# A decoder layer on eight cores: x and the first two weight slabs loaded as fp32 and cast on the chip

### What is the reference?

```python
p = jnp.einsum('bsd,dc->bsc', x, w_in[l])
ua, va, za, xb, cb, bb, zb, ga, gb = jnp.split(p, splits, axis=-1)
ya = chunked_sgu(ua, va, ln_v_g[l], ln_v_b[l], w_s[l], b_s[l]) * jax.nn.silu(za)
yb = short_gated_conv(xb, cb, bb, conv_w[l], conv_b[l]) * jax.nn.silu(zb)
merged = (gate_a * jnp.einsum('bse,ed->bsd', ya, w_oa[l])
          + gate_b * jnp.einsum('bse,ed->bsd', yb, w_ob[l]))
out = jnp.einsum('bsd,de->bse', merged, w_out[l])
x = layer_norm(DN_ALPHA * x + out, ln_g[l], ln_b[l])
```

### Which lines change?

The ten first loads (two slabs and eight pairs of x) are issued by SP as plain fp32 transfers, two halves each, into four staging buffers of 2x8 KB per partition. Those lie in x-sum slots that are written later. ScalarE casts the first half of each, VectorE the second, into the places where the casting loads put them before. The first two casts stand ahead of everything on both engines, the others at items 2, 4, 6, 10, 14, 18, 22 and 26 of their programs. SP issues load n once cast n-4 is done. Its three small loads come after the fourth load, and its stores after all ten. GpSimd keeps the remaining slabs; slab 2 is issued once x pair 1 is cast. Three setup tiles move, and the x sums wait for all of x.

```diff
--- before.py
+++ after.py
@@ -177,10 +177,28 @@
     STAT = view(ST_O, 2048, F32)
     XHALO = view(XH_O, 64, BF16, "p (k t) -> p k t", k=KC)
 
-    S_WSF = view(16384, 4096, F32, "p (h t) -> p h t", h=8)
-    S_WSF2 = view(16384, 4096, F32)
-    S_BS = view(20480, 4096, F32, "p (h t) -> p h t", h=8)
-    S_ONE = view(24576, 512, F32)
+    S_WSF = view(XB + 49152, 4096, F32, "p (h t) -> p h t", h=8)
+    S_WSF2 = view(XB + 49152, 4096, F32)
+    S_BS = view(XB + 53248, 4096, F32, "p (h t) -> p h t", h=8)
+    S_ONE = view(T_O + 30720, 512, F32)
+
+
+    RAW32 = [[view(o + i * 8192, 8192, F32) for i in range(2)] for o in (16384, 32768, XB + 16384, XB + 32768)]
+
+    FIRST = [("w", 0), ("x", 0), ("w", 1)] + [("x", i) for i in range(1, 8)]
+
+    def cast_dst(n, i):
+        kind, m = FIRST[n]
+        if kind == "w":
+            return RAW[m][:, i * 2048:(i + 1) * 2048]
+        tp, j, half = m // 4, m // 2 % 2, m % 2
+        return xplain(tp, i, j).rearrange("p (k t) -> p k t", k=8)[:, :, half * 256:(half + 1) * 256]
+
+    def cast_src(n, i):
+        return RAW32[n % 4][i] if FIRST[n][0] == "w" else RAW32[n % 4][i].rearrange("p (k t) -> p k t", k=8)
+
+    def raw_count(w): return 16 * (w // 3 + w % 3 // 2)
+    def cast_sem(n): return s_cw[FIRST[n][1]] if FIRST[n][0] == "w" else s_x[FIRST[n][1]]
     NHALF = STAT[:, 128:136]
     EPS_AP = STAT[:, 144:145]
 
@@ -217,6 +235,8 @@
     s_wsd = nc.alloc_semaphore("s_wsd")
     s_bsd = nc.alloc_semaphore("s_bsd")
     s_xh = nc.alloc_semaphore("s_xh")
+    s_cw = [nc.alloc_semaphore("s_cw%d" % i) for i in range(2)]
+    s_in = [[nc.alloc_semaphore("s_in%d_%d" % (b, i)) for i in range(2)] for b in range(4)]
     s_x = [nc.alloc_semaphore("s_x%d" % i) for i in range(8)]
     s_raw = [nc.alloc_semaphore("s_raw%d" % i) for i in range(3)]
     s_v = nc.alloc_semaphore("s_v")
@@ -276,7 +296,7 @@
 
     def run_pe(e):
         def raw(w):
-            e.wait_ge(s_raw[w % 3], 16 * (w // 3 + 1))
+            e.wait_ge(*((s_cw[w], 16) if w < 2 else (s_raw[w % 3], raw_count(w))))
 
 
         def product(out, lhs, rhs, more=False):
@@ -436,6 +456,11 @@
                          bias=pp_convb(2 * j + c), scale=pp_convw(2, 2 * j + c)).then_inc(s_tm, 1)
 
 
+        def cast(n):
+            e.wait_ge(s_in[n % 4][0], 16 * (n // 4 + 1))
+            e.activation(out=cast_dst(n, 0), in_=cast_src(n, 0), func=AF.Copy).then_inc(cast_sem(n), 8 if FIRST[n][0] == "w" else 16)
+
+
         def load_y(br, tp, q, at):
             if at == 0:
                 e.wait_ge(s_ys, 16 * (16 * br + 14 + tp + 1))
@@ -443,7 +468,13 @@
             e.wait_ge(s_q, 7 * q + at + 1)
             e.dma_start(out=XR[br][b], in_=y_d[br * 2 + tp][:, b]).then_inc(s_yb[br][b], 16)
 
+        for n in range(2):
+            cast(n)
         for n in range(128):
+            if n in (2, 4):
+                cast(2 + n // 4)
+            elif n % 4 == 2 and n // 4 + 3 < 10:
+                cast(n // 4 + 3)
             e.wait_ge(s_v, n + 1)
             if n >= 12:
                 e.wait_ge(s_dv, dv_vh((n - 12) // 8, (n - 12) % 8))
@@ -539,11 +570,16 @@
 
 
     def run_dve(e):
+
+        def cast(n):
+            e.wait_ge(s_in[n % 4][1], 16 * (n // 4 + 1))
+            e.tensor_copy(out=cast_dst(n, 1), in_=cast_src(n, 1)).then_inc(cast_sem(n), 8 if FIRST[n][0] == "w" else 16)
+
         def xsum(tp, b):
             i, j, op = {2: ((0, 0), (1, 1), ALU.add), 3: ((0, 1), (1, 1), ALU.subtract), 4: ((1, 0), (0, 0), ALU.subtract),
                         5: ((0, 0), (0, 1), ALU.add), 6: ((1, 0), (1, 1), ALU.add)}[b]
-            for t in range(4):
-                e.wait_ge(s_x[tp * 4 + t], 32)
+            for t in range(8):
+                e.wait_ge(s_x[t], 32)
             e.tensor_tensor(out=XRF[tp][b], in0=xplain(tp, *i), in1=xplain(tp, *j), op=op).then_inc(s_xs, 1)
 
 
@@ -552,7 +588,7 @@
                                                (3, (1, 0), (0, 0), ALU.subtract, 4), (2, (0, 0), (0, 1), ALU.add, 6),
                                                (4, (0, 1), (1, 1), ALU.subtract, 7))[i]
             if i == 0:
-                e.wait_ge(s_raw[w % 3], 16 * (w // 3 + 1))
+                e.wait_ge(s_raw[w % 3], raw_count(w))
             if w == NV:
                 e.wait_ge(s_v, 8 * 14)
             elif w == NV + 1:
@@ -911,12 +953,6 @@
             src = w_v_d[w] if w < NV else w_q_d[w - NV] if w < NV + 64 else wo_s[(w - NV - 64) % 16]
             e.dma_start(out=RAW[w % 3], in_=src).then_inc(s_raw[w % 3], 16)
 
-        def load_x(tp, j, half):
-            for par in range(2):
-                dst = xplain(tp, par, j).rearrange("p (k t) -> p k t", k=8)[:, :, half * 256:(half + 1) * 256]
-                src = xT_d[((tp * 2 + j) * 2 + half) * 2 + par].rearrange("p (k t) -> p k t", k=8)
-                e.dma_start(out=dst, in_=src).then_inc(s_x[tp * 4 + j * 2 + half], 16)
-
         def begin(q):
             for w in range(NV + 2, NSLAB):
                 if LOAD_AT[w] == q:
@@ -926,19 +962,10 @@
                         e.wait_ge(s_q, 7 * (LAST_Q[w - 3] + 1))
                     load_slab(w)
 
-        load_slab(0)
-        load_x(0, 0, 0)
-        load_slab(1)
-        load_x(0, 0, 1)
         e.wait_ge(s_wsd, 16)
         e.affine_select(out=S_WSF, in_=S_WSF, pattern=[[0, 8], [1, 128]], compare_op=ALU.is_ge, fill=0.0, base=0,
                         channel_multiplier=-1).then_inc(s_tri, 1)
-        load_x(0, 1, 0)
-        load_x(0, 1, 1)
-        load_x(1, 0, 0)
-        load_x(1, 0, 1)
-        load_x(1, 1, 0)
-        load_x(1, 1, 1)
+        e.wait_ge(s_x[1], 32)
         load_slab(2)
         e.dma_start(out=XHALO, in_=xh_d.rearrange("p (k t) -> p k t", k=KC)).then_inc(s_xh, 16)
         for g in range(16):
@@ -994,11 +1021,21 @@
             e.tensor_tensor(out=XY[c % NXY], in0=XY[c % NXY], in1=LNB, op=ALU.add).then_inc(s_lb, 1)
 
 
-    def run_sp(e):
+    def run_sp_small(e):
         e.dma_start(out=PP, in_=pp_d).then_inc(s_pp, 16)
         e.dma_start(out=S_WSF, in_=wsT_d.rearrange("p (h t) -> p h t", h=8)).then_inc(s_wsd, 16)
         e.dma_start(out=S_BS, in_=bass.AP(bs_t, 0, [[0, 128], [128, 8], [1, 128]])).then_inc(s_bsd, 16)
 
+    def run_sp(e):
+        for n, (kind, m) in enumerate(FIRST):
+            if n >= 4:
+                k, mm = FIRST[n - 4]
+                e.wait_ge(s_cw[mm] if k == "w" else s_x[mm], 16 if k == "w" else 32)
+            for i in range(2):
+                src = w_v_d[m][:, i * 2048:(i + 1) * 2048] if kind == "w" else xT_d[2 * m + i]
+                e.dma_start(out=RAW32[n % 4][i], in_=src).then_inc(s_in[n % 4][i], 16)
+            if n == 3:
+                run_sp_small(e)
         def store_mx(g):
             tp, t = divmod(g % 4, 2)
             for i in range(4):
```

### What does the profiler show before the change?

One profiled execution on the slowest core, in us unless ns is written; L12 is line 12 of the kernel. 1 busy time (PEld: TensorE's weight loads), 2 busy tenths in 40 slices (PEclk: granted clock), 3 DMA queues, 4 the chain that ended last, 5 costly groups with the idle time before them and its releaser, 6 DMA issues.

```text
span 2563.0 us, 38175 instructions; the slowest of 8 cores (2543.3 to 2563.0 us)
## 1 busy us (share of the span) xinstructions
PE 2458.3 (96%) x12580; PEld 1221.6 (48%) x12580; DVE 1680.8 (66%) x2749; ACT 506.4 (20%) x797; POOL 350.8 (14%) x313
## 2 busy tenths in 40 slices
PE   5999899999999999999999999999998986999998
PEld 4788644444444444444444444444443433444443
DVE  2577766766676876767768764444457865884755
ACT  1111133333322121121121222222210000000211
POOL 2111022122100000000000000000002212321432
PEclk9999899999999999999999999999999998999999
DMA  9844544644536454546352244554496696669542
GB/s 146 136 103 101 112 128 116 143 120 111 133 74 124 84 111 98 99 95 128 69 109 58 54 99 128 139 156 133 132 315 227 209 292 227 208 191 317 214 187 93
DMA packets 117262, 366.41 MB, mean 143 GB/s; under 512 B 8528, under 2 KB 61904, under 8 KB 87248
## 3 DMA queue, kind: packets, MB, share of 16 engines
q0 software_dynamic: 34256, 151.01, 29.9%
q1 hardware_dynamic: 78496, 183.07, 21.7%
q10 hardware_dynamic: 4320, 29.89, 3.5%
HBM read 368.13 MB, written 130.02 MB: 194 GB/s over the span
## 4 chain that ended last, share of the span: by engine, by line
PE 79%; DMA 12%; DVE 6%; issue 2%; POOL 1%; DVEq 0%; SPq 0%; ACT 0%; POOLq 0%; ACTq 0%
PE ps L284 69%; PE ps L415 7%; DMA mx_s<-arena 3%; DMA mg_s<-arena 3%; DVE arena L660 2%; DMA arena<-y_s 2%; DMA arena<-xT 2%; DVE arena L671 1%; DMA arena<-wo_s 1%; PE ps L322 1%; DMA arena<-wf_s 1%; DVE arena L562 1%; DVE arena L547 1%; POOL arena L986 1%; DVE arena L612 1%
## 5 line engine op out<-in xcount | busy, mean ns | idle before, releaser
L284 PE MATMUL ps<-arena 128*128 128x512 bf16 x8960 | 1950.3, 380 | 47.9 <-DVE arena L574 39.4
L284 PEld LDWEIGHTS ps<-arena 128*128 128x128 bf16 x8960 | 875.7, 98 | 1113.7 <-issue 72.4
L562 DVE TENSOR_TENSOR arena<-arena 128x1024 bf16<-128x1024 bf16 x480 | 342.9, 757 | 44.4 <-DMA arena<-wo_s 42.6
L301 PE MATMUL ps<-arena 128*128 128x256 bf16 x2048 | 237.4, 280 | 35.1 <-DMA arena<-xT 34.5
L301 PEld LDWEIGHTS ps<-arena 128*128 128x128 bf16 x2048 | 204.7, 100 | 64.9 <-issue 37.1
L415 PE MATMUL ps<-arena 128*128 128x512 bf16 x1024 | 223.0, 381 | 3.7 <-DMA arena<-wf_s 3.7
L425 ACT ACTIVATE arena<-ps 128x512 f32<-128x512 f32 x160 | 95.6, 597 | 629.2 <-PE ps L284 629.1
L912 POOL DMA_DIRECT2D arena<-w_q x64 | 34.8, 544 | 1168.5 <-PE ps L284 1140.7
L574 DVE TENSOR_TENSOR arena<-ps,arena 128x512 f32<-128x512 f32 x160 | 109.5, 684 | 124.0 <-PE ps L284 124.0
L579 DVE TENSOR_TENSOR arena<-arena,ps 128x512 f32<-128x512 f32 x160 | 110.0, 687 | 97.0 <-PE ps L284 85.9
L584 DVE TENSOR_TENSOR ps<-arena,ps 128x512 f32<-128x512 f32 x160 | 111.3, 696 | 83.1 <-PE ps L284 71.6
(11 more groups left out here) (65 smaller groups left out, 1057.6 us busy)
## 6 DMA issues: line engine op xcount, KB each, us to landing
arena<-w_q POOLq DMA_DIRECT2D x64, 1024.0 KB, 9.6
g_s<-arena SPq DMA_DIRECT2D x32, 1024.0 KB, 9.2
arena<-g_s SPq DMA_DIRECT2D x128, 256.0 KB, 5.2
arena<-wo_s POOLq DMA_DIRECT2D x32, 1024.0 KB, 9.0
y_s<-arena SPq DMA_DIRECT2D x32, 896.0 KB, 7.2
arena<-y_s ACTq DMA_DIRECT2D x28, 1024.0 KB, 19.7
mx_s<-arena SPq DMA_DIRECT2D x64, 256.0 KB, 4.3
arena<-mx_s SPq DMA_DIRECT2D x16, 1024.0 KB, 6.2
```

What stands on the lines that cost most here:

```text
L284: m = e.matmul(out, lhs[:, k, :], rhs[:, k, :], start=(k == 0 and not more), stop=(k == 7), skip_group_check=more)
L301: m = e.matmul(ps[:, n % 4, 0:256], xk[:, k // 2, c * 128:(c + 1) * 128], wv[:, k, :], start=(k == 0), stop=(k == KC - 1))
L562: e.tensor_tensor(out=SUMF[w % 2][:, k], in0=plainf(w, ai, aj), in1=plainf(w, bi, bj), op=op).then_inc(s_ws, 1)
```

### How fast was the old version?

| | |
|---|---|
| median of 3 runs | 2568.26 us (2563.82 to 2940.23) |
| the profiled execution: its own time | 2564.56 us |
| the profiled execution: span of the slowest core | 2563.0 us (cores 2543.3 to 2563.0) |
| TensorE (PE) busy | 2458.3 us, 96% |
| VectorE (DVE) busy | 1680.8 us, 66% |
| ScalarE (ACT) busy | 506.4 us, 20% |
| GpSimd (POOL) busy | 350.8 us, 14% |
| PE busy in 0:20, 20:40, 40:60, 60:80, 80:100, 100:120 us | 0.00, 11.42, 18.96, 19.36, 14.72, 19.94 us |
| DMA share in the same stretches | 0.87, 1.18, 1.26, 1.28, 1.05, 0.79 |

### Did it help?

Change in run time: +0.75%.

The kernel became slower by less than 1%. Executions gave 2584.89 and 2585.05 us with the change, and a median of 2565.27 us before: a ratio of 1.0075, 95% interval 1.0046 to 1.0104. Four executions in a later series had a median of 2583.0 us against 2562.7 us, a ratio of 1.0086 (1.0062 to 1.0110).

What follows compares the result with a forecast made beforehand. TensorE bounds the kernel but waits for input during its first 104 us; late VectorE casts move group 3's end from 104.2 to near 114 us, +10 us, and later work is unchanged, giving 2577 us, range 2561 to 2592.

Steps and rivals of the forecast that it cites:

- The main cause: VectorE's casts of x pieces 3, 5 and 7, behind the previous group's tail at items 10, 18 and 26, cancel nearly all gain.
- The size: At the end of group 3: near 114 us instead of 104.2, +10 us, so 2577 us for the kernel.
- (1): On TensorE, group 0 was to end near 37 us instead of 46.8.
- (2): At item 10, TensorE was to get x piece 3 at 37 + 14 = 51 us, against 53.03 before.
- (3): At item 18, mix_out's store queues until about 77 us and TensorE resumes near 82, not 66.
- (4): Six items after the resumption at item 18 take 10.5 us; then item 26 starts near 103 us, against 90.84.
- a risk: A lowered clock after the stalls, or slower loads, would add 10 to 15 us.
- The store: In mix_out(0), the store VectorE's fourth tile waits for queues behind the fp32 loads until about 77 us; before, 76.04.
- The rival way: Store not behind the loads: item 18 starts near 71 us, group 3 ends near 104, 2566 us; no separate chance given.
- the gain of the loads: During the first loads, everything was to have landed at about 74 us instead of 91.

### Why was the prediction nearly right, and half the size?

**The main cause.** The forecast said that casts of x pairs 3, 5 and 7 stand at items 10, 18 and 26 of VectorE's program (an item is 16 matmuls of 128x256, a group is eight items), which is behind the tail of the group before (mix_out, normalization, two statistics), and that TensorE needs them at those very items. This is what happened, at items 18 and 26 in full and at item 10 in part. TensorE stood 9.88, 10.33 and 7.45 us before the three items on core 7, each time released by VectorE's cast. For the last two the data had landed 18 and 30 us before the cast. For the first they had landed 2.8 us before it, so most of that wait was for the data. With VectorE's three halves moved ahead of the tail, and ScalarE's from items 10, 18 and 26 to 8, 16 and 24, the same loads and casts took 2565.71 us, against 2583.0 with the change and 2562.7 before it. With no cast and no fp32 load at all, a memset of one element per partition at the same places in the kernel before cost 26.7 us on the slowest of four cores.

**The sum for core 7.** Group 3 ended at 124.0 us instead of 104.1, counted to the matmuls that follow it. The first matmul came 3.3 us earlier (20.71 against 23.98). All waits after it added up to 34.7 us (2.58 + 2.69 + 1.72 + 9.88 + 10.33 + 7.45) against 11.6 (0.42 + 4.18 + 1.04 + 0.64 + 2.06 + 3.22), so 23.1 more. 23.1 - 3.3 is 19.8 of the 20.0 us. The time that TensorE was at work before that point was 68.7 against 68.5 us.

**The size.** The forecast was +10 us and 2577 us; the runs gave about +20 (19.7 and 20.3 between the medians of two series) and 2585. Four terms were too small. (1) Group 0 was to end near 37 us and ended at 41.8 (34.61 + 7.15): the second half of x pair 0 was cast only at 19.34 us, and TensorE stood 2.58 and 2.69 us for the casts of slab 1 and pair 1, whose second halves had landed only at 25.7 and 32.4 us. (2) Pair 3 was to be usable at 51 us, set by VectorE alone, which was to begin item 8 eleven us after group 0's end. VectorE began it at 55.98, 14.2 us after, since the cast of pair 2 at item 6 held it 4.15 us for a transfer. But the forecast had no term for when pair 3 lands. It landed at 54.4 us, later than the 52.8 of the kernel before, and without VectorE's delay item 10 would still have started near 55.9 (an estimate: the landing, the cast of 1.23 us, and 0.26 us from a cast's end to the matmul) instead of 58.7. (3) The store and with it item 18 came 4 to 5 us late, which the next paragraph tells. (4) The six items after each wait were taken at 10.5 us. They took 13.39, 13.00 and 12.54 us at a mean granted clock of 0.50 to 0.62 at their start (10.64 us at full clock). The forecast kept this as a risk, not in the sum.

**The store.** It was to queue behind the loads and hold VectorE until about 77 us. This is what the traces show. On core 7 the store was issued at 74.50 us and landed at 80.75, right behind the last load at 80.1, and VectorE's fourth tile, which needs the buffer of the first, came at 80.84 after a wait of 5.10 us. In five profiled executions of the change and of its three variants with casts moved, on all eight cores of each, the first store landed 0.6 to 1.2 us after the last load, wherever its issue fell. The store of the next group, with no load left, took 3.31 us. The size was short by 4 us because the last load landed at 80.1 us and not near 74. It does not follow that the old queue was better: under the casting loads the same store took 9.88 us. The store alone is also not the cause. With the casts moved VectorE waited 8.16 us for it, and the kernel was level with the one before; it costs time because a cast that TensorE needs stood behind it. The rival way, an item 18 started near 71 us, did not occur.

**Where the gain of the loads went.** Loading had to end at about 74 us instead of 91. The last load landed at 80.1 us, so 10.5 of the 17 us came. They came only at the end: x pairs 3, 4 and 5 landed at 54.4, 60.7 and 67.2 us, against 52.8, 59.7 and 67.6 before, pairs 6 and 7 at 73.7 and 80.1 against 82.1 and 90.6. Fp32 came in only slightly faster than the casting queue had read it. From 20 to 40 us the core moved 154 GB/s before, which as bf16 stands for about 308 GB/s of fp32 read (an estimate, twice the bytes written), and 343 GB/s after, at a DMA share of 1.00. In addition slab 2, which landed last before (96.2 us), now went in parallel from 35.4 to 51.3 us, just ahead of pair 3; the core's rate from 40 to 60 us was 280 GB/s. That this is why pair 3 lost its lead fits the times but was not tested by a run that holds slab 2 back. The last two pairs did come earlier, but before the change TensorE had waited only 2.06 + 3.22 us for them. Of the rate the Trainium skill ("DMA: Bandwidth & Descriptors", section "Where 436 GB/s comes from") says that the memory side allows each core about 358 GB/s, half of what a memory stack gives, and that this is what binds transfers between memory and the core; the 343 GB/s here lie just below it.

**The order of an engine's program.** The memset of 0.06 us waited its turn on VectorE while TensorE stood 7.50 us on each of four cores. By the Trainium skill ("PSUM — Partial Sum Buffer", section "Engine vs sequencer instructions") the queues of ScalarE, VectorE and GpSimd are strict first in, first out; this run agrees.

What stays open: with both engines' casts moved, 0.1% (3.0 us) remained. Its traces show two things in it that no run separates: pair 3's later landing, and the wait of 2.5 us on average before item 24 for the cast of pair 6, which stayed behind the tail.

### What carries over to other kernels?

When work is put on an engine that is off the critical path, ask where in its program it stands, not how busy the engine is. VectorE is busy 66% of the span, but at the start of each group it runs some 11 to 14 us behind TensorE, and whatever TensorE needs there inherits that lag. Put a conversion in front of the lagging tail, or on the engine that is in step, and check that what it waits for does not hold the tail in turn. A wait that ends on a cast is not yet a wait for the engine: look when the cast's data landed.

Before replacing a casting transfer by a plain one, compare the bytes read per second, not the bytes written.

### What did the runs show of the hardware?

- A cast of 128x2048 fp32 to bf16 took 1.23 us on VectorE and 1.90 us on ScalarE. On ScalarE, which is in step with TensorE, twice the length (waits of 4.39 us) cost less than VectorE's late half (7.45 to 10.33 us).
- After waits of 7 to 10 us TensorE had a mean granted clock of 0.50 to 0.62 in stretches of 5 and 6 us, and 96 matmuls took 12.5 to 13.4 us on core 7 instead of 10.64. The kernel before lost as much in its own, shorter waits for x (one run of 96 took 13.40 us there after 3.22 us idle), so the time at work was equal. A clock penalty must be counted on both sides.
- A 256 KB store issued on the queue of the plain loads landed 0.6 to 1.2 us after the last of them, on each of the eight cores in five profiled executions. With no load left it took 3.31 us, and on a queue of its own under the casting loads 9.88 us.
- The plain loads, with one casting load beside them, kept the DMA share at 0.96 to 1.01 from 20 to 80 us. The casting loads showed 1.18 from 20 to 40 us, when no transfer of SP's queue was under way (1.25 of the casting queue alone from 40 to 60 us). So a share above 1 did not need a second queue here, and it is not a sign of more bytes: they moved 147 to 154 GB/s of bf16.
